# Reordering work on five engines in the mixer stage of a decoder layer: copies ahead of loads, a norm ahead of gates, pooled products ahead of a convolution

## The chip, the cores and the metric

One Trainium2 chip, all 8 cores. Each core runs the same program on one prompt of 2048 tokens and on 16 of the 128 sample tokens. The metric is device time in microseconds of the slowest core, as the median of several runs.

## The reference

One layer with D = 1024, prompt (8, 2048, 1024) and samples (128, 1, 1024):

```python
h = rmsnorm(x, g_mix); u = h @ w_in                      # 1024 -> 512 (a) + 512 (val) + 512 (gate)
glu = val * sigmoid(gate)
ya = pool_mixer(a)      # trailing means over 2/4/8/16 tokens, minus the token, a 128x128 map for each group
yb = silu(layernorm(depthwise_conv31(glu)))
x = x + concat([ya, yb]) @ w_out
x = x + cross_attn(rmsnorm(x), mk, mv)                   # 4 heads, 256 memory tokens; mk, mv = rmsnorm(mem) @ w_k, w_v
x = x + (silu(h @ w_gate) * (h @ w_up)) @ w_down         # h = rmsnorm(x), 2816 wide
y = rmsnorm(x)
```

The last 15 rows of a, the last 30 of glu, and mk and mv are outputs as well.

## The kernel before, in words

Activations lie with channels on partitions and tokens along the free axis. A core's 16 sample tokens and 2048 prompt tokens make five tiles, numbered 0 to 4, of 264, 264, 512, 512 and 512 columns (TILES). Tiles 0 and 1 share one load of x (x0); tiles 2, 3 and 4 have x1, x2 and x3. The convolution and the pooling go by quarters of 512 prompt tokens: q = 0 is tiles 0 and 1 together, q = 1, 2, 3 are tiles 2, 3, 4 (QT).

Every engine has a program written out by hand (tensor_program, scalar_program, vector_program, gpsimd_program, sync_program). An engine works through its list in order; each operation waits on semaphores named by (step, tile, chunk). So a step late in one list holds all that stands behind it there. PSUM has eight banks taken in turn (Banks.take): a new group of matmuls waits until the group eight before it was read out.

The first 180 us are the mixer stage, in which the change lies:

- x2, x3 and mem are loads by SyncE (SP), one queue. w_in, w_out, wmap and the identity are loads by GpSimd (POOL), another.
- norm_sum(key) (TensorE, L363 to L367) sums squares that ScalarE made (squares, L739) and VectorE or GpSimd added up (chunk_adds, L1071); norm_rstd (L759, L762) makes the reciprocal root with Ln and Exp; norm_rows (L1094) on VectorE multiplies. For the memory norm, key ("mem", 0), the additions are GpSimd's and the rows go to mnt; its last row also frees the buffer of mem, over which the second half of w_out is loaded (L1615).
- w_in_pair(t, j) (TensorE, value at L400, gate at L360) makes a pair of channel blocks; sigmoid(t, j) (ScalarE, L776 and L780) and gate and glu (VectorE, L1111, L1173, L1179) turn it into the convolution's input G. glu of tile 2 on copies the last 30 columns of G to its head (L1173), so it waits until the copies out of G for the quarter before have landed.
- shifted(q) (SyncE, L1717) makes those copies: eight DMAs from G to R, at four shifts, two channel blocks each; the first four need glu(t, 1), the last four glu(t, 3), and beyond q = 0 also the convolution of the quarter before. conv(q) (TensorE, L435) is 128 matmuls over R, 32 for each of four blocks; conv_copy(q) (ScalarE, L803, L805) reads its banks out.
- The samples' convolution is on GpSimd (sample_conv, L1552 to L1564), from sc; its result goes through four small copies by SyncE (L1735) and conv_sample (ScalarE, L811, L812) into tile 0, ahead of ln_squares(0).
- LayerNorm of tile t: ln_squares (ScalarE, L822), ln_sums (TensorE, L360), ln_stats and ln_centre and ln_scale (VectorE, L1199 to L1221), ln_rstd and ln_silu (ScalarE, L828, L830, L836).
- windows(q) (GpSimd, L1519) makes the trailing sums of a channel group at a time and pooled(q) (VectorE, L1189) the mean minus the token; windows of a group waits for pooled of the group before. pool_map(q) (TensorE, L424) is the 128x128 map, mapped(t) (ScalarE, L845) its scale and bias. a_halo (GpSimd, L1530) waits for pooled(q-1, 3), and a_late(2) on VectorE (L1137) waits for a_halo(1).
- w_out_part(t) (TensorE, L360) needs mapped(t) and ln_silu(t); out_adds (VectorE, L1228) adds it to x.

Behind that come the memory's keys and values, attention, and the feed-forward network, from about 230 us to the end; no line of them is touched.

Of the kernel before, what the change touches and what calls it, by code (L numbers as in the profile page):

```python
# [184 lines left out]
def build_program():  # L185
# [24 lines left out]
    id_d = din("ident", [128, 128])  # L210
# [9 lines left out]
    with ExitStack() as es:  # L220
# [125 lines left out]
        def tensor_program(e, S):  # L346
# [16 lines left out]
            def norm_sum(key):  # L363
                n = norm_cols(key)[1]
                b = bank_for("lnv", *key)
                e.wait_ge(*S.at(adder(key), *key, 7))
                e.matmul(out=bank(b)[:, 0:n], lhsT=onesf, rhs=acc[acc_of(key)][:, 0:n], start=True, stop=True).then_inc(  # L367
                    *S.up("sum", *key))
# [21 lines left out]
            def w_in_pair(t, j):  # L390
                n, h0 = TILES[t][1], hcol(t)
                rhs = [H[:, k, h0:h0 + n] for k in range(8)]
                if t == 0:
                    e.wait_ge(*S.at("w_in%d" % j))
                b = bank_for("glu", t, j)
                for k in range(8):
                    if j == 0 and t != 1:

                        e.wait_ge(*(S.at("h_scaled", k) if t == 2 else S.at("h", "n1", t, k)))
                    i = e.matmul(out=bank(b)[:, 0:n], lhsT=w_in[:, 2 * j, k, :], rhs=rhs[k], start=(k == 0), stop=(k == 7))  # L400
                i.then_inc(*S.up("v_ps", t, j))
                b = bank_for("gr" if late(t) else "sig", t, j)
                group(bank(b)[:, 0:n], [(w_in[:, 2 * j + 1, k, :], rhs[k]) for k in range(8)]).then_inc(*S.up("g_ps", t, j))
# [23 lines left out]
            def conv(q, cs=range(4)):  # L427
                for c in cs:
                    b = bank_for("cyv", QT[q][-1], c)
                    if q == 0 and c == 0:  # L430
                        e.wait_ge(*S.at("diag"))
                    e.wait_ge(*S.at("rc%d" % (c // 2), q, 3))
                    for k in range(8):
                        for h in range(4):
                            i = e.matmul(out=bank(b)[32 * h:32 * h + 32, :], lhsT=diag[:, 4 * c + h, k, :],  # L435
                                         rhs=R[:, c // 2, h, c % 2, 4 * k:4 * k + 512], start=(k == 0), stop=(k == 7))
                    i.then_inc(*S.up("conv_ps", q, c))
# [154 lines left out]
            norm_sum(("n1", 3))  # L592
            conv(0, (2, 3))
            w_in_pair(3, 0)
            w_in_pair(3, 1)
            norm_sum(("mem", 0))
            w_in_pair(3, 2)
            w_in_pair(3, 3)
            ln_sums(0)
            ln_sums(1)  # L600
            conv(1, (0, 1))
            pool_map(0)
            conv(1, (2, 3))
            w_out_part(0, range(8))
            w_out_part(1, range(8))
            ln_sums(2)
# [120 lines left out]
        def scalar_program(e, S):  # L727
# [86 lines left out]
            def ln_squares(t):  # L814
                n, y0 = TILES[t][1], 264 * (t == 1)
                for c in range(4):
                    e.wait_ge(*S.at("cyv", t, c))
                    if t == 0 and c == 0:
                        e.wait_ge(*S.at("cy_sample"))
                    if t > 0 and c == 0:  # L820
                        e.wait_ge(*S.at("ln_ps", t - 1, 1))
                    e.activation(out=sqc[:, c, 0:n], in_=cy[:, c, y0:y0 + n], func=AF.Square).then_inc(*S.up("lsq", t, c))  # L822
# [89 lines left out]
            norm_rstd(("n1", 3))  # L912
            squares(("mem", 0), 4, 8, [])
            conv_copy(0)
            for j in range(4):
                sigmoid(3, j)
            conv_sample()
            ln_squares(0)
            ln_squares(1)
            norm_rstd(("mem", 0))  # L920
            ln_rstd(0)
            ln_rstd(1)
            ln_silu(0)
            ln_silu(1)
            conv_copy(1, (0, 1))
            mapped(0)
            mapped(1)
            conv_copy(1, (2, 3))
            ln_squares(2)
            squares(("n1", 4), 0, 8, [("x3a",), ("x3b",)])  # L930
            ln_rstd(2)
# [157 lines left out]
        def vector_program(e, S):  # L1089
# [246 lines left out]
            glu(2, 3)  # L1336
            a_late(2)
            h1(3)
            for j in range(4):
                glu(3, j)  # L1340
            ln_stats(0)
# [2 lines left out]
            ln_centre(1)  # L1344
            ln_scale(0)
            ln_scale(1)
            norm_rows(("mem", 0), C_GMEM, lambda k: mnt[:, k // 2, k % 2, :], src=mem)
            pooled(1, (0, 1))
            out_adds(0, range(8))
            pooled(1, (2,))  # L1350
# [134 lines left out]
        def gpsimd_program(e, S):  # L1485
# [114 lines left out]
            e.wait_ge(*S.at("w_in3"))  # L1600
            load_w_in(5)
            windows(0)
            sample_conv((0, 1))
            a_halo(1)
            adds(("mem", 0), 1, 8)
            sample_conv((2, 3))
            e.wait_ge(*S.at("w_in5"))
            e.dma_start(out=wmap, in_=wmap_d).then_inc(*S.dma("wmap"))
            e.dma_start(out=idb, in_=id_d).then_inc(*S.dma("idb"))
            e.dma_start(out=w_out[:, 0:4], in_=w_out_d[:, 0:4]).then_inc(*S.dma("w_out0"))  # L1610
            sample_windows()
            pooled_sample()
            windows(1, (0,))
# [76 lines left out]
        def sync_program(e, S):  # L1690
# [33 lines left out]
            e.wait_ge(*S.at("w_in4"))  # L1724
            load_x(1, 1)
            e.wait_ge(*S.at("w_in5"))
            e.dma_start(out=sc[:, :, 0:30, :], in_=sc_d).then_inc(*S.dma("sc"))
            e.dma_start(out=mem, in_=mem_d).then_inc(*S.dma("mem"))
            load_x(2, 0, 1)
            shifted(0)  # L1730
            e.dma_start(out=sp[:, :, 0:15, :], in_=sp_d).then_inc(*S.dma("sp"))
            shifted(1)
            e.wait_ge(*S.at("cy_s", 3))
# [162 lines left out]
```

## Time and profile before

| | us |
|---|---|
| median of 3 runs | 953.09 |
| lowest, highest | 951.1, 986.11 |
| the profiled execution, its own time | 954.22 |
| span of its slowest core (core 6) | 952.7 |
| spans of the other cores | 937.2 to 948.7 |
| TensorE busy on core 6 | 852.2 (89%) |
| VectorE, ScalarE, GpSimd busy | 476.9, 350.5, 185.0 |

The span goes from a core's first to its last instruction. The time of the execution is 1.5 us more than the longest span. Times within the trace count from the start of the core's span.

### The profile page before, as it was taken

To read this page: it belongs to the slowest core of one execution; us is meant where nothing else is said; L and a number is where in the kernel's file an instruction comes from. 1 tells how busy PE (TensorE), PEld (TensorE's weight loads), DVE (VectorE), ACT (ScalarE), POOL (GpSimd) and SP (SyncE) were. 2 spreads that over 40 slices of the span, in tenths; PEclk is the share of its full clock that TensorE was granted. 3 is DMA by queue.
4 is the path that set the end of the run, shared out by engine and by line. 5 is a ranking of instruction groups with operands and counts; after the bars stand their busy time and mean duration, and the time that the engine had idled before them with its cause. 6 is when DMAs were issued, how large, how long until landed. Compare 5 with 4: busy or idle time off the path is not lost.

```text
span 952.7 us, 15595 instructions; the slowest of 8 cores (937.2 to 952.7 us)
## 1 busy us (share of the span) xinstructions
PE 852.2 (89%) x5269; PEld 461.6 (48%) x5338; DVE 476.9 (50%) x889; ACT 350.5 (37%) x689; POOL 185.0 (19%) x233
## 2 busy tenths in 40 slices
PE   3868778899998989979899989999999999999984
PEld 2623336344645344434344457444585447644563
DVE  5548355555676754645654353223333334245755
ACT  3534483638616745523432131111111110114563
POOL 2037625323204544010011100000001000000340
PEclk9988879999999999989999999999999999999997
DMA  8894874085598424655754930800007100000323
GB/s 171 207 229 55 151 163 69 13 139 99 120 170 172 75 34 78 111 92 100 142 89 81 164 67 2 166 1 0 1 1 138 29 1 1 1 1 1 133 89 136
DMA packets 29228, 83.16 MB, mean 87 GB/s; under 512 B 3680, under 2 KB 18272, under 8 KB 26464
## 3 DMA queue, kind: packets, MB, share of 16 engines
q0 software_dynamic: 10368, 49.98, 29.9%
q1 hardware_dynamic: 18784, 32.20, 14.5%
q8 instruction: 45, 0.74, 0.3%
q14 instruction: 31, 0.25, 0.1%
HBM read 111.13 MB, written 12.12 MB: 129 GB/s over the span
## 4 chain that ended last, share of the span: by engine, by line
PE 68%; DMA 11%; DVE 7%; ACT 5%; issue 5%; POOL 2%; SPq 1%; DVEq 0%; ACTq 0%; POOLq 0%
PE ps L360 63%; DMA arena<-arena 3%; DMA arena<-w_in 3%; DVE arena L1071 2%; DVE arena L1094 2%; DMA arena<-w_out 2%; POOL arena L1071 2%; PE ps L435 1%; ACT arena L869 1%; DMA arena<-x 1%; DMA arena<-ck 1%; PE ps L367 1%; DMA arena<-cv 1%; ACT arena L739 1%; ACT L759 1%
## 5 line engine op out<-in xcount | busy, mean ns | idle before, releaser
L360 PE MATMUL ps<-arena 128*128 128x512 bf16 (+3 forms) x4122 | 748.5, 340 | 42.0 <-DVE arena L1179 10.7
L360 PEld LDWEIGHTS ps<-arena 128*128 128x128 bf16 x4184 | 403.4, 99 | 376.7 <-issue 66.4
L1434 DVE TENSOR_TENSOR arena<-ps,arena 128x512 bf16<-128x512 f32 (+1 forms) x110 | 64.3, 587 | 212.3 <-PE ps L360 184.6
L1009 ACT ACTIVATE arena<-ps 128x512 f32<-128x512 f32 (+1 forms) x110 | 56.0, 512 | 304.7 <-PE ps L360 304.3
L1244 DVE TENSOR_TENSOR arena<-arena,ps 128x512 f32<-128x512 f32 (+1 forms) x160 | 93.1, 584 | 63.9 <-PE ps L360 61.1
L739 ACT ACTIVATE arena<-arena 128x512 f32<-128x512 f32 (+2 forms) x152 | 80.2, 560 | 94.3 <-DVE arena L1071 56.0
L1071 DVE TENSOR_TENSOR arena<-arena 128x512 f32<-128x512 f32 (+1 forms) x94 | 61.7, 656 | 27.2 <-ACT arena L739 14.2
L1071 POOL TENSOR_TENSOR arena<-arena 128x512 f32<-128x512 f32 (+1 forms) x42 | 51.4, 1224 | 47.2 <-ACT arena L739 33.9
L1519 POOL TENSOR_TENSOR arena<-arena 128x526 f32<-128x526 f32 (+3 forms) x40 | 44.8, 1120 | 77.0 <-DVE arena L1189 36.3
L1083 POOL TENSOR_TENSOR arena<-arena 128x512 f32<-128x512 f32 x16 | 20.3, 1308 | 188.0 <-ACT arena L762 188.0
L1580 POOL DMA_DIRECT2D arena<-w_ffn x22 | 11.7, 546 | 218.3 <-PE ps L360 209.5
L869 ACT ACTIVATE arena<-ps,arena 128x256 bf16<-128x256 f32 x64 | 35.2, 560 | 21.8 <-DVE arena L1275 21.8
L1094 DVE SCALAR_TENSOR_TENSOR arena<-arena 128x512 bf16<-128x512 f32 (+2 forms) x64 | 41.5, 710 | 1.7 <-ACT arena L762 1.7
L400 PE MATMUL ps<-arena 128*128 128x512 bf16 (+1 forms) x154 | 34.0, 353 | 8.3 <-DVE arena L1094 8.0
L367 PE MATMUL ps<-arena 128*128 128x512 f32 (+2 forms) x30 | 15.3, 594 | 24.4 <-DVE arena L1071 22.1
L1264 DVE TENSOR_REDUCE arena<-ps 128x2 f32<-128x512 f32 x32 | 21.7, 687 | 28.6 <-PE ps L360 28.6
L1228 DVE TENSOR_TENSOR arena<-arena,ps 128x512 f32<-128x512 f32 (+1 forms) x40 | 22.8, 582 | 25.7 <-PE ps L360 25.7
L435 PE MATMUL ps<-arena 128*32 128x512 bf16 x512 | 34.3, 432 | 0.3 <-ACT arena L845 0.2
L1237 DVE TENSOR_TENSOR arena<-arena,ps 128x512 f32<-128x512 f32 x32 | 21.4, 685 | 16.0 <-PE ps L360 15.6
L400 PEld LDWEIGHTS ps<-arena 128*128 128x128 bf16 x160 | 16.2, 102 | 24.7 <-issue 15.2
L759 ACT ACT_TABLE_LOAD x11 | 14.1, 1283 | 29.4 <-PE ps L367 29.4
L435 PEld LDWEIGHTS ps<-arena 128*32 128x32 bf16 x512 | 15.2, 108 | 18.7 <-issue 9.1
(128 smaller groups left out, 476.6 us busy)
## 6 DMA issues: line engine op xcount, KB each, us to landing
arena<-w_ffn POOLq DMA_DIRECT2D x22, 768.0 KB, 11.8
arena<-arena SPq DMA_DIRECT2D x32, 270.0 KB, 9.4
arena<-ck POOLq DMA_DIRECT2D x16, 512.0 KB, 6.9
arena<-cv POOLq DMA_DIRECT2D x16, 512.0 KB, 7.0
arena<-x SPq DMA_DIRECT2D x6, 1024.0 KB, 9.5
y<-arena SPq DMA_DIRECT2D x6, 1024.0 KB, 4.0
arena<-w_in POOLq DMA_DIRECT2D x6, 512.0 KB, 6.9
arena<-x SPq DMA_DIRECT2D x2, 1056.0 KB, 8.8
```

What stands on the lines that cost most here:

```text
L360: ins = e.matmul(out=out, lhsT=l, rhs=r, start=(i == 0), stop=(i == n - 1))
L367: e.matmul(out=bank(b)[:, 0:n], lhsT=onesf, rhs=acc[acc_of(key)][:, 0:n], start=True, stop=True).then_inc(*S.up("sum", *key))
L400: i = e.matmul(out=bank(b)[:, 0:n], lhsT=w_in[:, 2 * j, k, :], rhs=rhs[k], start=(k == 0), stop=(k == 7))
L435: i = e.matmul(out=bank(b)[32 * h:32 * h + 32, :], lhsT=diag[:, 4 * c + h, k, :], rhs=R[:, c // 2, h, c % 2, 4 * k:4 * k + 512], start=(k ...
L739: e.activation(out=sq[:, k % 2, 0:n], in_=mem[:, k, :] if key[0] == "mem" else xs(k, c0, n), func=AF.Square).then_inc(*S.up("sq", *key, k))
L869: e.activation(out=pr[p_slot(n)][:, h * 256:(h + 1) * 256], in_=bank(B_("ex", n, h // 2 * 2 + 1))[:, (h % 2) * 256:(h % 2) * 256 + 256], f ...
L1009: e.activation(out=fsg[:, i_step % 2, 0:n], in_=bank(B_("silu", bk, t, j))[:, 0:n], func=AF.Silu).then_inc(*S.up("silu", bk, t, j))
L1071: e.tensor_tensor(out=t[:, 0:n], in0=sq[:, 0, 0:n] if k == 1 else t[:, 0:n], in1=sq[:, k % 2, 0:n], op=ALU.add).then_inc(*S.up(name, *key, k))
L1094: e.scalar_tensor_tensor(out=dst(k), in0=src[:, k, c0:c0 + n] if src else xs(k, c0, n), scalar=col(gain + k), in1=acc[acc_of(key)][:, 0:n] ...
L1244: e.tensor_tensor(out=x, in0=x, in1=bank(B_("xf", bk, t, d))[:, 0:n], op=ALU.add).then_inc(*S.up("xf", bk, t, d))
L1434: e.tensor_tensor(out=inter[i_tile % 2][:, j, 0:n], in0=bank(B_("inter", bk, t, j))[:, 0:n], in1=fsg[:, i_step % 2, 0:n], op=ALU.mult).the ...
L1519: e.tensor_tensor(out=dst[:, lo:527], in0=src[:, lo:527], in1=src[:, lo - sh:527 - sh], op=ALU.add).then_inc(*(S.up("win", q, g) if last e ...
```

## The change

Only orders are changed; no operation is added or taken away.

- SyncE: shifted(0) goes ahead of the loads of sc, x2 and mem, and x2 goes ahead of mem.
- GpSimd: the issue of wmap, the identity and the first half of w_out goes ahead of the samples' convolution.
- The memory norm: TensorE's sum goes ahead of w_in_pair(3, 1), ScalarE's root ahead of the sigmoids of tile 3, VectorE's rows ahead of glu(3, ...). ScalarE's sigmoid(3, 3) goes behind ln_squares(0).
- TensorE: conv(1) is one piece, behind pool_map(0). ScalarE: mapped(0) and mapped(1) go ahead of ln_silu(0) and ln_silu(1), and conv_copy(1) is one piece behind these.

```diff
@@ tensor_program @@
             w_in_pair(3, 0)
+            norm_sum(("mem", 0))
             w_in_pair(3, 1)
-            norm_sum(("mem", 0))
             w_in_pair(3, 2)
             w_in_pair(3, 3)
             ln_sums(0)
             ln_sums(1)
-            conv(1, (0, 1))
             pool_map(0)
-            conv(1, (2, 3))
+            conv(1)
             w_out_part(0, range(8))
@@ scalar_program @@
             conv_copy(0)
-            for j in range(4):
-                sigmoid(3, j)
+            norm_rstd(("mem", 0))
+            sigmoid(3, 0)
+            sigmoid(3, 1)
+            sigmoid(3, 2)
             conv_sample()
             ln_squares(0)
+            sigmoid(3, 3)
             ln_squares(1)
-            norm_rstd(("mem", 0))
             ln_rstd(0)
             ln_rstd(1)
+            mapped(0)
+            mapped(1)
             ln_silu(0)
             ln_silu(1)
-            conv_copy(1, (0, 1))
-            mapped(0)
-            mapped(1)
-            conv_copy(1, (2, 3))
+            conv_copy(1)
             ln_squares(2)
@@ vector_program @@
             h1(3)
+            norm_rows(("mem", 0), C_GMEM, lambda k: mnt[:, k // 2, k % 2, :], src=mem)
             for j in range(4):
                 glu(3, j)
...
             ln_scale(1)
-            norm_rows(("mem", 0), C_GMEM, lambda k: mnt[:, k // 2, k % 2, :], src=mem)
             pooled(1, (0, 1))
@@ gpsimd_program @@
             windows(0)
+            e.wait_ge(*S.at("w_in5"))
+            e.dma_start(out=wmap, in_=wmap_d).then_inc(*S.dma("wmap"))
+            e.dma_start(out=idb, in_=id_d).then_inc(*S.dma("idb"))
+            e.dma_start(out=w_out[:, 0:4], in_=w_out_d[:, 0:4]).then_inc(*S.dma("w_out0"))
             sample_conv((0, 1))
             a_halo(1)
             adds(("mem", 0), 1, 8)
             sample_conv((2, 3))
-            e.wait_ge(*S.at("w_in5"))
-            e.dma_start(out=wmap, in_=wmap_d).then_inc(*S.dma("wmap"))
-            e.dma_start(out=idb, in_=id_d).then_inc(*S.dma("idb"))
-            e.dma_start(out=w_out[:, 0:4], in_=w_out_d[:, 0:4]).then_inc(*S.dma("w_out0"))
             sample_windows()
@@ sync_program @@
             e.wait_ge(*S.at("w_in5"))
+            shifted(0)
             e.dma_start(out=sc[:, :, 0:30, :], in_=sc_d).then_inc(*S.dma("sc"))
+            load_x(2, 0, 1)
             e.dma_start(out=mem, in_=mem_d).then_inc(*S.dma("mem"))
-            load_x(2, 0, 1)
-            shifted(0)
             e.dma_start(out=sp[:, :, 0:15, :], in_=sp_d).then_inc(*S.dma("sp"))
```

## Rows read from the trace of the kernel before

**Rows 1.** Spans and granted clock of two of the eight cores.
```profile
core 5: 948.7 us, clock 0.964
core 6: 952.7 us, clock 0.958
```
**Rows 2.** Waits within VectorE, TensorE and GpSimd, core 6, 60 to 140 us: timeline (start, length, engine, line, operation, idle before).
```profile
68.21 0.18 DVE L1173 COPY arena<-arena 128x30 bf16<-128x30 bf16 x1 [6.67 <-DMA arena<-arena]
69.33 11.34 PE L360 MATMUL ps<-arena 128*128 128x512 bf16 x40 [9.21 <-DVE arena L1179]
70.72 2.57 POOL L1519 TENSOR_TENSOR arena<-arena 128x524 f32<-128x524 f32 x2 [6.85 <-DVE arena L1189]
```
**Rows 3.** The chain that ended last, core 6, 100 to 150 us: two DMAs on it.
```profile
108.86 8.32 DMA arena<-arena
133.18 14.95 DMA arena<-w_out
```
**Rows 4.** Timeline of SyncE's queue, core 6.
```profile
39.77 0.68 SPq L1727 DMA_DIRECT2D arena<-sc  x1
41.16 2.22 SPq L1698 DMA_DIRECT2D arena<-x  x2
43.54 14.43 SPq L1717 DMA_DIRECT2D arena<-arena  x8
```
**Rows 5.** Line L1698 from 39 to 46 us: the two loads of x2, issue to landing.
```profile
DMA to landing us min/median/max: 14.5/17.3/20.1
```
**Rows 6.** Line L1717 at 86.2 us: two copies of shifted(1), 270 KB each.
```profile
L1717 SPq DMA_DIRECT2D arena<-arena x2: 633/634/636, 85.8 to 86.5; - x2
DMA to landing us min/median/max: 7.9/8.7/9.6
```
**Rows 7.** Timeline of GpSimd, core 6.
```profile
75.64 1.03 POOL L1552 TENSOR_TENSOR arena<-arena 128x496 f32<-128x496 f32 x1
...
105.88 0.62 POOL L1608 DMA_DIRECT2D arena<-wmap  x1 [0.15 <-issue]
...
155.24 1.47 POOL L1071 TENSOR_TENSOR arena<-arena 128x512 f32<-128x512 f32 x1 [0.20 <-POOL arena L1071]
...
157.94 3.67 POOL L1519 TENSOR_TENSOR arena<-arena 128x524 f32<-128x524 f32 x3 [0.20 <-POOL arena L1519]
```
**Rows 8.** Timeline of VectorE, core 6.
```profile
91.26 8.69 DVE L1094 SCALAR_TENSOR_TENSOR arena<-arena 128x512 bf16<-128x512 f32 x8 [1.74 <-ACT arena L762]
...
120.73 1.46 DVE L1213 TENSOR_TENSOR arena<-arena 128x264 f32<-128x264 f32 x4
...
129.38 3.25 DVE L1094 SCALAR_TENSOR_TENSOR arena<-arena 128x256 bf16<-128x256 f32 x8
...
170.66 6.18 DVE L1094 SCALAR_TENSOR_TENSOR arena<-arena 128x512 bf16<-128x512 f32 x8
```
**Rows 9.** Timeline of TensorE, core 6.
```profile
118.08 0.61 PE L360 MATMUL ps<-arena 128*128 128x264 bf16 x4 [2.56 <-ACT arena L812]
...
124.73 5.79 PE L435 MATMUL ps<-arena 128*32 128x512 bf16 x64
...
148.37 14.35 PE L360 MATMUL ps<-arena 128*128 128x264 bf16 x103 [3.58 <-DMA arena<-w_out]
```
**Rows 10.** Timeline of ScalarE, core 6.
```profile
121.74 1.28 ACT L759 ACT_TABLE_LOAD   x1
123.03 0.47 ACT L759 ACTIVATE arena<-ps,arena 128x256 f32<-128x256 f32 x1
...
128.43 4.09 ACT L836 ACTIVATE arena<-arena 128x264 bf16<-128x264 f32 x8
...
134.91 3.82 ACT L845 ACTIVATE arena<-ps,arena 128x264 bf16<-128x264 f32 x8
...
142.40 2.18 ACT L822 ACTIVATE arena<-arena 128x512 bf16<-128x512 f32 x4
```
**Rows 11.** Timeline of TensorE, core 5: its wait that answers to the one of rows 2.
```profile
66.55 10.82 PE L360 MATMUL ps<-arena 128*128 128x512 bf16 x40 [5.37 <-DVE arena L1179]
```

## The prediction

> **What bounds the kernel now.** I read the spans of the cores first, since the slowest sets the time: core 6 takes 952.7 us, core 5 948.7 [rows 1]. The change lies in the first 180 us, so I read there the chain that ended last, and then each engine's timeline for the idle time ahead of an instruction. No engine bounds this stage; TensorE waits in turn for one of the others. On core 6 VectorE stands 6.67 us ahead of its copy of G's tail, until the shifted copies have landed, and TensorE 9.21 us behind it; GpSimd's windows stand for 6.85 us too [rows 2]. Later TensorE waits 2.56 us for the samples' convolution (conv_sample), which hangs on four small copies, of which the last was issued at 108.86 and landed 8.32 us later [rows 3, 9]. Then 3.58 us for the second half of w_out, whose load took 14.95 us from its issue at 133.18; that issue waits for the memory norm's last row [rows 3, 9]. I follow the changed order on core 6 up to h1(4), the norm of the last tile, which begins at 170.66 [rows 8]. Whatever lies behind it starts on events, not at a time of day, and is untouched, so I carry the gain there to the end.
>
> **Copies first.** SyncE came free at 39.77 [rows 4]; glu(1, 3) was done soon after, so the eight copies can be issued from there. Alone on the queue a fourth copy landed 9.6 us after its issue, and two that were issued 0.7 us apart landed 2.4 us apart, at 85.8 + 7.9 = 93.7 and 86.5 + 9.6 = 96.1 [rows 6]. So the first four are there at 39.8 + 1.9 + 9.6 = 51.3 and the last at 51.3 + 4 × 2.4 = 61. VectorE comes to its copy at 68.21 - 6.67 = 61.5, and the wait is gone: 6.7 us for VectorE, and for GpSimd's windows behind it. What is late next are the loads. From 39.77 to the landing of x2's first half at 41.2 + 14.5 = 55.7, 3008 KB came in (sc, mem and that half, 960 + 1024 + 1024 KB by their shapes), 190 KB a us [rows 4, 5]. In the new order 1984 KB (sc and that half) follow on the copies, 10.4 us: 61 + 10.4 = 71.4 if nothing overlaps, and about 62 if loads and copies run as mixed as before, when x2 was there before the last copy was. The first copies, issued at 43.54, and x2's second half, landed at 61.7, did overlap, so I take 66. The squares of tile 3 are wanted by VectorE at 66.2 (6.7 earlier than before); two of them take 1.1 us. So x2's first half costs from 65.1 on, but GpSimd gives up 1.9 us anyway (next paragraph), and up to 67 it costs nothing on top. Bounds: 0 to 4.4 us; I take 0.
>
> **Three issues ahead of the samples' convolution.** On GpSimd's list they stand before sample_conv; each took up to 0.62 us [rows 7], so 1.9 us. GpSimd's chain (sample_conv, a_halo(1), the memory norm's additions) began at 75.64 [rows 7]; it now begins at 75.6 - 6.7 + 1.9 = 70.8. Behind it stand a_late(2), the squares of mem and, on ScalarE behind these, norm_rstd(n1, 3), and so h1(3), which began at 91.26 [rows 8]. It moves by 4.8, to 86.5. sc is there well before 70.8, if x2 is there at 66, and mem is wanted at 78.
>
> **Memory's norm ahead.** h1(3) takes 8.7 us [rows 8], so the first gates' products end at 99.3 (104.1 before), and norm_sum(mem) stands behind them, 0.6. Ln and Exp take 0.9 us and need no table load, since Ln's table is still in from tile 3's norm; the load that stood ahead of them, 1.28 us [rows 10], comes later, ahead of ln_rstd(0). VectorE's eight rows take 3.25 us [rows 8], up to 4.6 beside a busy GpSimd (by the ratio 8.69 to 6.18 of h1(3) and h1(4)): glu(3, 0) is done at 106 to 107. TensorE doesn't feel it, as the bank it frees is wanted by the last gates' group, at 109.5. Cost on the path 0; up to 1 if VectorE is slower. GpSimd's convolution ends at 105.9 - 4.8 = 101.1, the last small copy is issued 3 us later, at 104.1. It took 8.32 us with w_out's first half under way beside it [rows 3]; that load is over long before now. Bounds for it: 2.4 us, the time between two landings of far larger copies [rows 6], and 8.3. I take 5: 109.1. TensorE ends tile 3's gates at 111.2, which now sets ln_sums(0): 118.08 [rows 9] becomes 111.2, a gain of 6.9. With 8.3 it is 112.4 and then ln_squares(0) and sigmoid(3, 3) queue behind it: 2 us less.
>
> **Pooled products ahead.** ln_sums(0) to (1) run 111.2 to 115. VectorE has glu(3, 3) done at 113, then ln_stats(0), ln_centre(0), ln_stats(1) at some 1.46 each [rows 8]: 117.4. The eight pool_map groups take banks that these free, so they end at 117.6. ln_rstd(1) takes 1 us: 118.5, and behind it on ScalarE is mapped(0), which frees the bank for the first block of conv(1): that begins at 119.0, after TensorE sat nearly idle for 4 us. This is a new wait. conv(1)'s 128 matmuls take 7.0 us if they run at full clock and at most 2 × 5.79 = 11.6 by the row of half of them [rows 9]; I take 9: 128.0. ScalarE meanwhile: mapped 3.82, table load 1.28, ln_silu 4.09, conv_copy(1) some 4.8 [rows 10], from 118.5 to 132.5. w_out_part begins at 128.3 and has 32 products done at 132, where before it was 144.8 (148.37 - 3.58). w_out's second half is issued at about 108 now and lands by 123 even with 14.95, so that wait is gone: group 33 goes from 148.4 to 132, 16 us.
>
> **What is given back.** ln_squares(2) takes 2.18 from 132.5. Tile 4's squares and GpSimd's additions behind it took from 144.6 to 156.7 [rows 7, 10], 12.1: they end at 146.9, while TensorE is done with w_out_part and ln_sums(2) at about 144.5. Then GpSimd must do windows(1, 3), which ended 4.9 us after the additions (161.6) [rows 7]: 151.8, pooled(1, 3) to 152.6, ln_scale(2) 3.4 us to 156.1. h1(4) begins at about 156.3 instead of 170.66: the gain on core 6 is 14.3, and GpSimd and ScalarE, which hid behind w_out's load, are the bound that keeps it from 16.
>
> A table switch, by the Trainium skill (ScalarE: Activation LUTs, What ACT_TABLE_LOAD costs), is the load of 1283 ns and a drain of some 1380 more. Here the load is 1.28 us and the next activation starts 1.29 after it began [rows 10], so the trace disagrees with the second part. By the page, one more switch (ln_silu's) would stand on ScalarE's new path, and the gain would be 12.9.
>
> **Sum.** Core 6: 952.7 - 14.3 = 938.4. Core 5 waited only 5.37 us where core 6 waited 9.21 [rows 2, 11]. If the rest is the same it gains 3.8 less, and I allow 1.3 less for waits that may be shorter there too: 9.2, to 939.5. It is then the slowest. The profiled execution took 954.22 for a span of 952.7; with the same 1.5 the new one is 941.0. The median of the runs shown, 953.1, is 1.1 below the profiled one. I leave this inside the range and say 941.
>
> **Rivals.** (A) Part of it is lost in the new waits: x2 at 69 instead of 66 (2 us), the small copies at 8.3 (2 us), conv(1) at 11 instead of 9 us (2 us), VectorE's rows (1 us). For it: TensorE's slow conv rows, and a wait on TensorE moved and not removed. Against it: each has slack beside it. Each of two or three is paid: 941 + 6 = 947.
> (B) More: VectorE's wait falls by all of TensorE's 9.2 us (TensorE then runs the 40 matmuls of rows 2 faster, 8.5 for 11.34), and conv(1) takes 7. For it: those rows. Against: VectorE, not TensorE, sets the pace behind them. 941 - 7 = 934.
> (C) The other side: the loads of x2 starve behind the copies. VectorE, TensorE and ScalarE all come to stand on squares of tile 3, one for one. It decides once x2's first half lands past 67 + 13 = 80, which eats the whole gain, at 1984 KB in 19 us or more, 104 KB a us. For it: copies alone run at 270/2.4 = 113 KB a us, the lowest rate in the rows. Against it: the loads themselves ran at 190 and more. Landing at 83 gives 957. The Trainium skill says that on each DMA engine descriptors are consumed in ring order (DMA: Bandwidth & Descriptors, Queues, rings and completion order); by that strictly the loads wait for all eight copies. As worked out above from rows, that is a landing at 71.4 and 4.4 us of the gain, 945, which lies inside A; the trace shows an overlap instead [rows 4, 5]: the first copy of 43.54 was under way while x2 still came in.
> (D) The reordering changes nothing that counts, since another core is slowest by something else later on: 950 to 953. Against it: all cores have the same stage.
>
> **Chances.** Forecast (937 to 944) 0.50, A 0.24, B 0.10, C 0.06, D 0.10. The range for 8 in 10 is 934 to 950. Two per cent, about what a measurement of this kernel tells from no change, is 19 us, or 934 and 972. Faster than that is the outer part of B, 0.06; slower the far end of C, 0.02; within it 0.92.
>
> **What would show it.** Right: no idle time at VectorE's L1173 for a DMA near 61 us; h1(3) near 86 us; ln_sums(0) near 111; no wait for w_out; a wait of TensorE ahead of conv(1) near 119 for ScalarE's L845; h1(4) near 156, waiting on GpSimd and not on TensorE. Wrong: squares of tile 3 (L739) that wait for x beyond 67 us, a small copy that lands beyond 110, or a new wait behind 180 us that takes the gain again.

## The result and the profile after

| | before | after |
|---|---|---|
| median, us (4 runs each, side by side) | 952.88 | 946.25 |
| lowest, highest of after | | 945.87, 946.64 |
| ratio after/before, 95% interval | | 0.9927 [0.9907, 0.9948] |
| the profiled execution, its own time | 954.22 | 946.31 |
| span of the slowest core | 952.7 (core 6) | 944.8 (core 3) |
| mean span of the eight cores | 943.6 | 937.8 |

The change gains 6.6 us. 941.0 was forecast (a gain of 12), with 934 to 950 as the range; the narrower band that got half of the chances, 937 to 944, does not hold 946.25. A second measurement of the same kernel (e5, below) gave 943.52, ratio 0.9906 [0.9887, 0.9926]: 9.5 us, inside that band. Any kernel here has some executions in which cores of one half of the chip show a lower granted clock and the time is some per cent longer, and 986.11 of before is taken for one; the ratios, and all figures over several executions below, leave them out.

The spans of the cores after the change (span, mean granted TensorE clock) answer to [rows 1]:

```profile
core 3: 944.8 us, clock 0.964
core 5: 939.5 us, clock 0.966
core 6: 941.8 us, clock 0.964
```

Core 6 gained 10.9 us, core 5 9.2; core 3, which took 945.9 before, gained 1.1 and is now the slowest.

The timeline of core 6 after the change (start, duration, engine, line, operation, and in brackets the idle time ahead with what ended it). The change shifts line numbers by one or two: L810, L811 and L844 here are L811, L812 and L845 of before.

```profile
62.91 0.40 DVE L1173 COPY arena<-arena 128x30 bf16<-128x30 bf16 x1 [0.55 <-DVE arena L1111]
...
64.24 10.48 PE L360 MATMUL ps<-arena 128*128 128x512 bf16 x40 [3.30 <-DVE arena L1179]
...
66.74 1.15 ACT L738 ACTIVATE arena<-arena 128x512 f32<-128x512 f32 x2 [4.81 <-DMA arena<-x]
...
70.62 0.59 POOL L1604 DMA_DIRECT2D arena<-wmap  x1
...
87.60 8.69 DVE L1094 SCALAR_TENSOR_TENSOR arena<-arena 128x512 bf16<-128x512 f32 x8 [1.76 <-ACT arena L761]
...
101.54 3.34 DVE L1094 SCALAR_TENSOR_TENSOR arena<-arena 128x256 bf16<-128x256 f32 x8 [5.26 <-ACT arena L761]
...
102.30 2.43 SPq L1735 DMA_DIRECT2D arena<-arena  x4
...
107.42 0.60 ACT L779 ACTIVATE arena<-ps 128x512 f32<-128x512 f32 x1 [2.86 <-PE ps L360]
107.92 0.25 ACT L810 ACTIVATE arena<-arena 128x64 f32<-128x64 f32 x1
...
110.16 0.63 POOL L1615 DMA_DIRECT2D arena<-w_out  x1
...
113.23 0.61 PE L360 MATMUL ps<-arena 128*128 128x264 bf16 x4 [1.15 <-ACT arena L821]
...
118.92 9.18 PE L435 MATMUL ps<-arena 128*32 128x512 bf16 x128 [1.21 <-ACT arena L844]
...
128.03 16.30 PE L360 MATMUL ps<-arena 128*128 128x264 bf16 x135
...
144.94 1.47 POOL L1071 TENSOR_TENSOR arena<-arena 128x512 f32<-128x512 f32 x1 [0.20 <-POOL arena L1071]
...
146.06 5.28 DVE L1213 TENSOR_TENSOR arena<-arena 128x512 f32<-128x512 f32 x4
...
148.08 4.39 POOL L1519 TENSOR_TENSOR arena<-arena 128x524 f32<-128x524 f32 x3 [0.20 <-POOL arena L1519]
...
153.18 3.40 DVE L1221 TENSOR_TENSOR arena<-arena 128x512 f32<-128x512 f32 x4
...
156.50 4.20 DVE L1094 SCALAR_TENSOR_TENSOR arena<-arena 128x512 bf16<-128x512 f32 x5
```

Read it against [rows 2, 3, 7, 8, 9]. VectorE's copy no longer waits for a DMA (6.67 before), and TensorE behind it waits 3.30 instead of 9.21. The samples' convolution (L810) follows on a sigmoid and not on its copies. TensorE waits 1.21 us ahead of conv(1) for mapped(0), and runs 135 matmuls from 128.03 in one piece: the 3.58 us for w_out are gone. GpSimd's additions end at 146.41, its windows(1, 3) at 152.5, and h1(4) begins at 156.50 instead of 170.66.

The same marks on all eight cores, from the timelines of each profiled execution (start of VectorE's first instruction of the step, us):

| | h1(3), mean | first out_adds, mean | h1(4), mean | h1(4), earliest and latest core | span behind h1(4), mean | the same, least and most |
|---|---|---|---|---|---|---|
| before | 87.2 | 137.9 | 164.6 | 160.5, 170.7 | 779.0 | 774.5, 784.1 |
| after | 87.3 | 129.4 | 156.7 | 155.5, 158.0 | 781.1 | 775.3, 787.2 |

So the mean core gained 7.9 us at h1(4), not core 6's 14.2 (the cores' gains run from 4.6 to 14.2). What lies behind the mark differs by some ten us between the cores of one execution, before and after alike; its mean over the cores is steady, between 778.9 and 781.7 in all fourteen profiled executions here (before, after, e1 to e12).

The cores go in pairs: 0 and 1, 2 and 3, 4 and 5, 6 and 7. Over 145 executions on record, before and changed, the two spans of a pair differ by 9.0 us in the mean and the means of two pairs by 2.6; which core of a pair is the slower one changes from execution to execution. Behind the mark the difference is mostly TensorE's waits for loads: the cached keys and values of the samples (ck, cv) and the weights of the feed-forward network (w_ffn). These are its waits behind the mark in the kernel after (what for: us in total, times, longest), first core 0, whose part behind the mark takes 782.4 us, then core 1, with 775.3:

```profile
PE ps L535 <- DMA arena<-ck: 5.6, 2, 2.8
PE ps L554 <- DMA arena<-cv: 3.0, 1, 3.0
PE ps L360 <- DMA arena<-w_ffn: 2.1, 2, 1.1
```

```profile
PE ps L535 <- DMA arena<-ck: 3.3, 2, 2.1
PE ps L554 <- DMA arena<-cv: 0.4, 1, 0.4
```

Core 0 waits 10.7 us for loads and core 1 3.7. Over the eight cores of the fourteen profiled executions these waits run from 3.2 to 14.3 us, and a line through the 112 points puts the part behind the mark at 773 us plus these waits (slope 1.0, correlation 0.84). What the two cores of a pair share, so that one of them gets its loads late, no run here shows.

A smaller part is the clock of TensorE. Core 3 gained 10.3 us at the mark (167.9 to 157.6) and lost 9.2 behind it: 4.3 of them between h1(4) and its first row maxima of attention, the rest in the feed-forward network and at the end. The table of stretches for this part of core 3 (stretch, its length; busy us of PE, PEld, DVE, ACT, POOL with their instructions; granted clock; DMA share; GB/s), first of the kernel before, then of the one after:

```profile
168.00:276.00 108.00, 103.14 (x782) 53.61 (x781) 66.45 (x118) 58.28 (x96) 27.52 (x31) 0.98 0.64 108
...
239.00:247.00 8.00, 8.00 (x64) 6.03 (x63) 7.52 (x15) 4.63 (x10) 0.00 (x0) 1.00 0.23 72
```

```profile
157.60:270.00 112.40, 107.75 (x783) 55.03 (x782) 66.29 (x119) 58.78 (x96) 27.65 (x31) 0.94 0.61 104
...
165.00:173.00 8.00, 8.00 (x46) 3.08 (x48) 1.67 (x6) 2.48 (x3) 1.06 (x1) 0.75 0.00 0
...
229.00:237.00 8.00, 8.00 (x47) 4.99 (x46) 6.26 (x10) 1.96 (x5) 0.00 (x0) 0.81 0.39 94
...
232.00:233.00 1.00, 1.00 (x6) 0.39 (x5) 1.00 (x2) 0.00 (x0) 0.00 (x0) 0.81 0.01 0
```

The same 782 and 783 matmuls keep TensorE busy 4.6 us longer, at a granted clock of 0.94 instead of 0.98, with VectorE, ScalarE and GpSimd as busy as before. No new wait stands there. Two things make the difference. Behind the waits for h1(4) the clock stood at 0.50, which is 1.2 GHz, for 3.4 us longer than before. And for 15 us, from 227 to 242, it reads 0.81 in stretches of a single microsecond too, with TensorE busy, where before it had 1.00 in the like stretch: a level of its own, neither 1.2 nor 2.4 GHz. Half of 3.4 us and 0.19 of 15 make the 4.6. Core 2, the other one of the pair, has the same 0.81 in the same microseconds; the other six cores have 1.00 there. Core 4 passes the whole part at 0.98 in 107.9 us. The traces don't tie this to the change: in e5, the same kernel, no core has the 0.81 there and this part takes 107.9 to 109.7 us on all eight, and yet core 3's part behind the mark is 787.0 again, with 11.1 us of waits for loads. Why the clock fell on this pair stays open.

### The profile page after: what moved, and what is told of

Read it like the earlier page. It is cut to its first block, busy times and chain, and to the rows that moved or that the text cites. A ratio compares the mean times of both kernels' runs of the same rounds, so it can differ in the third digit from the quotient of the medians.

```text
span 944.8 us, 15664 instructions; the slowest of 8 cores (930.8 to 944.8 us)
## 1 busy us (share of the span) xinstructions
PE 852.8 (90%) x5338; PEld 458.9 (49%) x5338; DVE 482.3 (51%) x889; ACT 350.5 (37%) x689; POOL 185.6 (20%) x233
## 4 chain that ended last, share of the span: by engine, by line
PE 69%; DVE 8%; ACT 7%; DMA 6%; issue 5%; POOL 4%; DVEq 0%; ACTq 0%; POOLq 0%; SPq 0%
PE ps L360 63%; DMA arena<-x 2%; DVE arena L1094 2%; POOL arena L1071 2%; DVE arena L1071 2%; DMA arena<-w_in 2%; PE ps L435 1%; PE ps L400 1%; ACT arena L868 1%; ACT arena L738 1%; PE ps L367 1%; DMA arena<-cv 1%; DMA arena<-ck 1%; POOL arena L1519 1%; DVE arena L1252 1%
## 5 line engine op out<-in xcount | busy, mean ns | idle before, releaser
L400 PE MATMUL ps<-arena 128*128 128x512 bf16 (+1 forms) x160 | 37.1, 363 | 8.1 <-DVE arena L1094 8.0
L435 PE MATMUL ps<-arena 128*32 128x512 bf16 x512 | 32.2, 413 | 4.3 <-DVE arena L1179 3.2
```

## The experiments

All ratios are against the kernel before, timed side by side. "Mark" is the mean over the cores of the start of h1(4): 164.6 before, 156.7 after. The theory under test from the first results on: the parts lie on one chain, and each removes a wait that another part lays bare; the rival was that they add up.

**e1: the copies alone.**

```diff
             e.wait_ge(*S.at("w_in5"))
+            shifted(0)
             e.dma_start(out=sc[:, :, 0:30, :], in_=sc_d).then_inc(*S.dma("sc"))
+            load_x(2, 0, 1)
             e.dma_start(out=mem, in_=mem_d).then_inc(*S.dma("mem"))
-            load_x(2, 0, 1)
-            shifted(0)
```

> The kernel before with one part of the change: on SyncE the shifted copies of quarter 0 go ahead of the loads of sc, x2 and mem. My theory: VectorE's wait for the copies near 61 us goes on all cores (it was some 0.9 us on four of them, 3 on three, 6.7 on core 6) and nothing behind it gives it back, so h1(4) begins 2.4 us earlier in the mean of the cores (164.6 before, so 162.2) and by 5 to 7 us on the latest core; the time falls by 2 to 5 us, to 948 to 951. Rival (the loads starve behind the copies): x2's squares start after 68 us and h1(4) is as late as before or later, the time 953 or more. Rival (all of the change's gain is here): the time is 946 to 947.

Measured: 952.23, ratio 0.9976 [0.9945, 1.0008]; mark 163.3, latest core 165.6 instead of 170.7. The wait at the copy is gone on every core, but the mean mark moves by only 1.3 us. TensorE's wait behind that copy is 3.3 us on all eight cores now; before it was 9.2 on core 6, 5.3 to 5.8 on three cores and 3.3 to 3.5 on four, so for half of the cores, one of each pair, there was nothing to win. That is less than I expected (a mark of 162.2, 948 to 951 us).

**e2: the memory norm alone** (norm_sum, norm_rstd, norm_rows ahead, sigmoid(3, 3) behind ln_squares(0)).

> The kernel before with the memory norm's part alone: its sum ahead of w_in_pair(3, 1), its root ahead of tile 3's sigmoids, its rows ahead of glu(3, 0), and sigmoid(3, 3) behind ln_squares(0). The SyncE and GpSimd orders stay as before. My theory: TensorE's 2.62 us wait for the memory's Ln and its wait for w_out's second half (1 to 4 us by core) both go, since that load is issued some 20 us earlier; the small copies' wait of 2.5 us stays. h1(4) begins 4 to 6 us earlier in the mean of the cores (159 to 160.5); the time falls by 4 to 6 us, to 947 to 949. Rival: the rows ahead of the gates cost VectorE and TensorE 3 to 4 us there and eat it: the time stays within 2 us of before.

Measured: 954.80, ratio 0.9999 [0.9977, 1.0021]; mark 164.3. I missed: I had expected a mark of 159 to 160.5. The timeline of its core 6 says why:

```profile
106.05 0.56 POOL L1612 DMA_DIRECT2D arena<-w_out  x1
...
117.51 0.26 ACT L811 ACTIVATE arena<-arena 128x64 f32<-128x64 f32 x1 [5.55 <-DMA arena<-arena]
...
134.00 0.38 PE L424 MATMUL ps<-arena 128*128 128x264 bf16 x1 [7.03 <-ACT arena L805]
```

The samples' convolution now stands ahead of the last sigmoid, and its copies, with w_out's first half issued beside them, come 5.55 us late; sigmoid(3, 3) and the LayerNorm queue behind it. Further on pool_map's seventh group waits 7.03 us for conv_copy, which stands behind eight ln_silu on ScalarE. w_out is there early, but nobody comes for it early.

**e3: the pooled products alone.**

```diff
             ln_sums(1)
-            conv(1, (0, 1))
             pool_map(0)
-            conv(1, (2, 3))
+            conv(1)
```

(and mapped ahead of ln_silu, conv_copy(1) in one piece, as in the change)

> The kernel before with the last part alone: pool_map(0) ahead of an undivided conv(1), mapped(0) and mapped(1) ahead of ln_silu(0), conv_copy(1) in one piece. My theory: it is worth nothing by itself, since w_out's second half, issued behind the memory norm's last row, still ends last: h1(4) within 1 us of before in the mean of the cores, the time within 1.5 us of before. There is a new wait of some 1 us at TensorE ahead of conv(1). Rival (this part carries the gain of the block from the LayerNorm sums to w_out, 5.8 us in my sum): the time is 947 to 949. Rival (the new wait costs): 955 or more.

Measured: 954.15, ratio 0.9998 [0.9979, 1.0017]; first out_adds 133.1 instead of 137.9, mark 165.0, worth nothing as expected. Its core 6:

```profile
127.37 0.61 POOL L1613 DMA_DIRECT2D arena<-w_out  x1 [16.62 <-DVE arena L1092]
128.83 3.77 PE L360 MATMUL ps<-arena 128*128 128x264 bf16 x32
...
140.01 14.01 PE L360 MATMUL ps<-arena 128*128 128x264 bf16 x104 [7.41 <-DMA arena<-w_out]
```

w_out_part begins earlier, has its 32 products of the first half, and waits 7.41 us for the second half, whose issue hangs on the memory norm. The gain of one wait is the length of the next.

**e9: the early issue of wmap, the identity and w_out's first half alone** (the GpSimd hunk of the change).

> The kernel before with one part alone: GpSimd's issue of wmap, the identity and the first half of w_out ahead of the samples' convolution. My theory: the last small copy lands some 5 us after its issue, not 9, so conv_sample starts 2 to 4 us earlier (110 in the mean of the cores, 112.8 before), but GpSimd's chain, and h1(3) behind it, comes 1 to 1.9 us later and TensorE reaches ln_sums(0) later by as much: h1(4) within 1.5 us of before (163 to 166), the time within 2 us. So the part that is worth 4 us in the changed kernel is worth nothing alone. Rival: it is worth the same alone, and the time is 948 to 950.

Measured: 954.91, ratio 1.0013 [0.9988, 1.0039]; mark 166.1. The first rows are of its core 6's timeline; the second fence is its view of DMA issues between 98 and 112 us (issues, KB of one, median us from issue to landing):

```profile
111.52 0.60 ACT L780 ACTIVATE arena<-ps 128x512 f32<-128x512 f32 x1 [2.85 <-PE ps L360]
112.01 0.25 ACT L811 ACTIVATE arena<-arena 128x64 f32<-128x64 f32 x1
```

```profile
arena<-arena SPq DMA_DIRECT2D x4, 8.0 KB, 1.7
```

The four small copies land in 1.7 us, where they took 6.4 before. There was little to win: in ScalarE's old order the fourth sigmoid of tile 3 stands ahead of conv_sample and waits for TensorE, here until 111.52, and before the change ScalarE waited for the copies only 0.3 to 3.1 us behind it (1.3 in the mean, 0.99 on core 6). I had put conv_sample's start down to the landing; it is mostly the order. And there was a cost: GpSimd's chain and h1(3) behind it came at 90.6 in the mean instead of 87.2, 3.4 us later and not the 1 to 1.9 that I expected, so conv_sample came later too, at 114.9 instead of 112.8. That this edit and that of the memory norm need each other is how I read it (in e2 the copies were late by 5.55 us, here they are early for nothing); the two without the rest were not run.

**e6, e7, e8: the change without one part.** e6 puts SyncE's old order back, e7 the three issues behind sample_conv((2, 3)), e8 the second convolution in two halves around pool_map(0) with conv_copy(1, (0, 1)) ahead of mapped(0).

e6: 

> The changed kernel with SyncE's old order (sc, mem and x2 ahead of the shifted copies of quarter 0). My theory now: the parts work on one chain and only together: memory's norm alone and the pooled products alone gave nothing. The copies are the one part that is worth the same alone and on top of the others: h1(4) begins 1 to 3 us later than in the changed kernel in the mean of the cores, the time is 2 to 4 us above it. Rival (copies first are the precondition of all the rest): the time is back at before.

e7: 

> The changed kernel with GpSimd's issue of wmap, the identity and the first half of w_out back behind the samples' convolution. In the run of the memory norm alone the samples' small copies landed some 11 us after their issue with that load beside them, in the changed kernel 5 us. My theory: they land 8 to 11 us after their last issue again, at 111 to 114 us, ln_squares(0) and sigmoid(3, 3) queue behind them, and h1(4) begins 1 to 4 us later than in the changed kernel, although GpSimd saves 1.9 us; the time is 1 to 4 us above it. Rival (the early issue only costs GpSimd its 1.9 us, and the landing has slack): h1(4) is up to 2 us earlier.

e8: 

> The changed kernel with the old order of conv(1), pool_map(0), mapped, ln_silu and conv_copy(1). In the run of the memory norm alone it took 19.2 us from ln_rstd(1) to the squares of tile 4, in the changed kernel 15.9, since the second half of conv(1) waits for pool_map's last group and that for conv_copy. My theory: h1(4) begins 3 us later than in the changed kernel (2 to 4), the time is 2 to 4 us above it, although alone this part was worth nothing. Rival (worth nothing here too, as ScalarE's list has the same work in either order): within 1 us.

| | median | ratio [95%] | mark | lost against e5 in us, at the mark |
|---|---|---|---|---|
| e6, without the copies | 946.36 | 0.9930 [0.9907, 0.9952] | 159.3 | 2.8, 3.1 |
| e7, without the early issue | 947.92 | 0.9952 [0.9936, 0.9969] | 160.1 | 4.4, 3.9 |
| e8, without pooled ahead | 947.34 | 0.9948 [0.9933, 0.9963] | 158.7 | 3.8, 2.5 |

All three came as the chain theory wants: alone, e1, e9 and e3 move the mark by +1.3, -1.5 and -0.4 us (a loss is negative); taken out of the whole, the same parts cost 3.1, 3.9 and 2.5. With the memory norm's +0.3 (e2) the four parts alone sum to -0.3 us at the mark, and the whole gives 7.9 to 8.3. The parts don't add up. The intervals of the three overlap, so their order among themselves is not settled, and that of e6 overlaps with e5's too. The memory norm was not taken out of the whole.

e6 also shows that a long wait for the copies is not a property of core 6: with SyncE's old order TensorE waits 3.30 us there in that execution, and 7.9 to 9.0 on cores 0, 3 and 7.

Core 6 of e7, timeline, then its DMA issues between 95 and 115 us; last the same view of the kernel after:

```profile
102.09 0.56 POOL L1610 DMA_DIRECT2D arena<-w_out  x1
...
114.51 0.26 ACT L810 ACTIVATE arena<-arena 128x64 f32<-128x64 f32 x1 [6.81 <-DMA arena<-arena]
```

```profile
arena<-w_out POOLq DMA_DIRECT2D x2, 1024.0 KB, 12.7
...
arena<-arena SPq DMA_DIRECT2D x4, 8.0 KB, 8.7
```

```profile
arena<-arena SPq DMA_DIRECT2D x4, 8.0 KB, 2.2
```

Beside a load of 1 MB on the other queue the small copies take 8.7 us, without it 2.2. On all eight cores it is 4.6 to 8.7 against 1.7 to 2.2. The Trainium skill (DMA: Bandwidth & Descriptors, Queues, rings and completion order) says that each DMA engine takes turns between the queues with work, a packet at a time; these rows agree in kind, since the copies advance during the load but late. And core 6 of e8, where pool_map waits as in e2:

```profile
128.04 0.38 PE L424 MATMUL ps<-arena 128*128 128x264 bf16 x1 [7.58 <-ACT arena L805]
```

**e5: the kernel after once more**, beside e6 to e8.

> The changed kernel itself, once more, beside the three that each undo one part. Every theory: 0.992 to 0.994 of before; h1(4) begins at 156 to 158 us in the mean of the cores.

Measured: 943.52, ratio 0.9906 [0.9887, 0.9926]; mark 156.2, slowest span 942.9 (core 3 again), mean span 936.7. At the mark it is within 0.5 us of the first profile; the mean behind it is 780.5.

**e10: w_out's first half late instead of early**, on top of the change: is it the place on GpSimd or the traffic?

```diff
             windows(0)
-            e.wait_ge(*S.at("w_in5"))
-            e.dma_start(out=wmap, in_=wmap_d).then_inc(*S.dma("wmap"))
-            e.dma_start(out=idb, in_=id_d).then_inc(*S.dma("idb"))
-            e.dma_start(out=w_out[:, 0:4], in_=w_out_d[:, 0:4]).then_inc(*S.dma("w_out0"))
             sample_conv((0, 1))
...
             sample_conv((2, 3))
+            e.wait_ge(*S.at("w_in5"))
+            e.dma_start(out=wmap, in_=wmap_d).then_inc(*S.dma("wmap"))
+            e.dma_start(out=idb, in_=id_d).then_inc(*S.dma("idb"))
...
+            e.dma_start(out=w_out[:, 0:4], in_=w_out_d[:, 0:4]).then_inc(*S.dma("w_out0"))
```

The last line stands just ahead of the issue of w_out's second half.

> The changed kernel, but wmap and the identity are issued behind the samples' convolution, as before, and the first half of w_out just ahead of its second half, behind windows(1, 0). It tells apart the two things that the early issue did: taking a MB off the DMA engines while the small copies are under way, and costing GpSimd 1.9 us. If it is the traffic that counts: conv_sample starts at 106 to 108, and h1(4) is at or up to 1 us ahead of the changed kernel's (155.5 to 156.5), not 160 as with the issue back in its old place. If the place as such counted, it would be at 159 to 161. Time 941 to 944.

Measured: 947.05, ratio 0.9916 [0.9887, 0.9944]; conv_sample at 107.9 as after the change, mark 157.3. Moving the load past the copies does for conv_sample what issuing it early does: it is the traffic. And it is the megabyte: wmap (128 KB) and the identity are still issued beside the small copies, and these land in 2.1 to 2.6 us. GpSimd's 1.9 us for the three issues don't show as a gain (h1(3) 87.1 against 87.3). The time is above the 941 to 944 that I expected, and no better than the kernel after's. The price is paid elsewhere: on seven of eight cores TensorE now waits for w_out's second half, as on its core 6:

```profile
136.41 12.69 PE L360 MATMUL ps<-arena 128*128 128x264 bf16 x103 [2.04 <-DMA arena<-w_out]
```

**e4: all of tile 3's windows ahead of tile 4's additions**, on top of the change. The forecast named GpSimd as the bound of its last step.

```diff
-            pooled(1, (0, 1))
+            pooled(1, (0, 1, 2))
             out_adds(0, range(8))
-            pooled(1, (2,))
@@ gpsimd_program @@
-            windows(1, (1, 2))
+            windows(1, (1, 2, 3))
             adds(("n1", 4), 1, 8)
-            windows(1, (3,))
```

> The changed kernel, and on top GpSimd makes all of windows(1) before the additions for tile 4's norm, with pooled(1, 2) on VectorE ahead of out_adds(0). This takes GpSimd's 6 us of windows from the path from norm_sum(n1, 4) to h1(4), the place where I say the change's gain of 16 us at w_out was cut to 14. My theory: h1(4) begins some 4 us earlier than in the changed kernel (156.7 in the mean of the cores, so 152.7), and the time falls by 2 to 4 us below the changed kernel's, to 942 to 944. Rival (TensorE's own work, not h1(4), is what comes last there): h1(4) earlier but the time within 1 us of the changed kernel's 946.

Measured: 941.06, ratio 0.9854 [0.9827, 0.9881]; mark 152.6. Core 6:

```profile
144.08 1.47 POOL L1071 TENSOR_TENSOR arena<-arena 128x512 f32<-128x512 f32 x1 [0.20 <-POOL arena L1071]
145.20 2.70 DVE L1213 TENSOR_TENSOR arena<-arena 128x512 f32<-128x512 f32 x4
...
147.82 0.68 DVE L1189 SCALAR_TENSOR_TENSOR arena<-arena 128x512 bf16<-128x512 f32 x1
148.42 2.52 DVE L1221 TENSOR_TENSOR arena<-arena 128x512 f32<-128x512 f32 x4
...
150.87 6.99 DVE L1094 SCALAR_TENSOR_TENSOR arena<-arena 128x512 bf16<-128x512 f32 x8
```

Behind the additions nothing of GpSimd's is left, pooled(1, 3) runs as soon as VectorE is free, and the mark is 4.1 us earlier than after the change. VectorE's four ln_centre (L1213) take 2.70 us instead of the 5.28 beside GpSimd's windows; before the change GpSimd was through with them 2.6 us earlier, and they took 2.49:

```profile
164.24 2.49 DVE L1213 TENSOR_TENSOR arena<-arena 128x512 f32<-128x512 f32 x4
```

e4's interval lies just below those of e5 and of the first comparison, so it beats the kernel after. It has the lowest time of all kernels here, but e11 and e12, with intervals that overlap with its own, may be as fast.

**e11: e4 and e10 together.**

> Both together: windows(1) done before tile 4's additions (that run gave h1(4) at 152.6 and 941.1 us) and w_out's first half late. My theory: as the windows run, less up to 1 us: h1(4) at 151.6 to 152.6, time 939.5 to 941.5. Rival: w_out's two halves, now behind one another, land too late for w_out_part(0) (needed from 128 us on): TensorE waits there and the time is above 943.

Measured: 942.27, ratio 0.9872 [0.9827, 0.9916]; mark 154.1. Not better than e4, and behind the 939.5 to 941.5 that I expected: its rival's waits are there, if not its 943. TensorE waits for w_out on six of eight cores, by 0.3 to 2.3 us.

**e12: e11, with tile 4's additions on VectorE** between the additions of w_out_part(1), and h1(4) ahead of ln_scale(2).

> The run before this one, and on top the additions for tile 4's norm on VectorE, one behind each out_adds(1), and h1(4) ahead of ln_scale(2). My theory: TensorE's 2.2 us wait ahead of norm_sum(n1, 4) goes, and h1(4) begins at 148 to 150, 3 us earlier; the time is 936.5 to 939. Rival (TensorE's own work bounds from there on, or ln_silu(2), now later, is missed): h1(4) earlier but the time within 1 us of the run before this one.

Measured: 942.00, ratio 0.9879 [0.9839, 0.9918]; mark 152.5. I missed by some 3 to 5 us. Its core 4, the latest at the mark:

```profile
130.18 3.76 PE L360 MATMUL ps<-arena 128*128 128x264 bf16 x32 [0.86 <-DMA arena<-w_out]
...
136.71 14.36 PE L360 MATMUL ps<-arena 128*128 128x264 bf16 x104 [2.77 <-DMA arena<-w_out]
...
157.23 7.00 DVE L1094 SCALAR_TENSOR_TENSOR arena<-arena 128x512 bf16<-128x512 f32 x8 [1.22 <-ACT arena L761]
```

w_out's halves are late by 3.6 us together; the additions and the norm then wait for w_out_part's own pace. That is not all of the miss: on the four cores without a wait for w_out h1(4) comes at 150.0 to 153.3, where I expected 148 to 150, and on core 2, one of them, it too waits 1.23 us for ScalarE's root (L761), behind ln_rstd(2) in ScalarE's list. The move off GpSimd was not tried on top of e4, so what it is worth without the late load is open.

## Why the prediction was right, and where it was off

**The steps up to h1(4), on core 6.** The place and the mechanism were as forecast:

| step | forecast | after |
|---|---|---|
| VectorE at its copy, no wait | 61.5 | 62.91 |
| squares of x2's first half | 66 | 66.74 |
| h1(3) | 86.5 | 87.60 |
| glu(3, 0) done | 106 to 107 | 106.0 |
| last small copy issued, time to land | 104.1, 5 | 104.7, 2.2 |
| TensorE behind ln_sums(1) | 115 | 113.8 |
| TensorE's waits ahead of conv(1) | 4 | 2.7 |
| conv(1) | 119.0, 9 us | 118.92, 9.18 us |
| GpSimd's additions end | 146.9 | 146.41 |
| windows(1, 3) end | 151.8 | 152.5 |
| h1(4) | 156.3 | 156.50 |

**The step that failed** is the last: "Whatever lies behind it starts on events, not at a time of day, and is untouched, so I carry the gain there to the end", and with it that core 5 "is then the slowest". Two things were wrong in it. The gain of core 6 was that core's in that execution: its wait for the copies was 9.21 us, where one core of each pair waited 3.3 to 3.5, and I looked at core 5 alone beside it, which with 5.37 was the late one of its pair too. The mean gain at the mark is 7.9 us in place of 14.3. And the part behind the mark is not a constant that goes with a core. Core 6's went from 782.0 to 785.3, core 5's from 784.1 to 781.5, core 3's from 778.0 to 787.2, with 3.2 us more of TensorE's waits for loads (7.7 to 10.9) and 4.3 us in the entry to attention, by the granted clock. In the mean of the cores the step held to some 2 us (779.0 to 781.1). Core 5's forecast span of 939.5 is what it took, but by two errors that cancel: it gained 6.6 at the mark and not 9.2. That its span is right is luck. The time is the worst of eight sums of a mark and a part behind it. The latest mark fell by 12.7 us, the mean by 7.9, and the time by 6.6 and 9.5 in two measurements. The mean mark after (156.7) and the longest part seen before (784.1) make 940.8, and 942.3 with the 1.5 around the span; with after's own longest part, 787.2, it is 945.4. The second measurement lies in between and the first 0.9 above. The mean span, over ten executions of before and five of after timed beside each other (e5), fell by 7.5 us (944.2 to 936.7), close to what the mean mark says.

**Terms that were mis-sized but cancelled.** x2's first half landed at 66.6 for a forecast of 66, but not as the sum has it. The sum gave the loads 190 KB a us and let them overlap with the copies. On core 6 the last copy landed at 61.8, sc at 64.0 and x2's first half at 66.6, in the order of their issue, and the bytes a us say the same (stretches of 3 us, GB/s last):

```profile
57.00:60.00 3.00, 2.95 (x15) 1.35 (x14) 1.28 (x3) 1.96 (x4) 0.43 (x1) 1.00 1.16 131
...
63.00:66.00 3.00, 1.76 (x7) 0.77 (x8) 2.79 (x5) 0.00 (x0) 1.91 (x4) 0.86 1.05 406
```

So the loads came for the greater part behind the copies, nearer to the strict order of rival C than to the overlap that I read from [rows 4, 5], and then at twice the rate that I gave them: 4.8 us behind the last copy instead of 10.4. The two errors cancel. The small copies were taken at 5 us between bounds of 2.4 and 8.3; they take 2.2, below the lower bound, and conv_sample follows on the sigmoid ahead of it. I also booked the three early issues on GpSimd as a cost of 1.9 us and priced the emptied DMA engines at 2 us; e7 shows 3.9 us at the mark for the part as a whole. VectorE came to its copy at 62.9 and h1(3) at 87.6, 1.1 to 1.4 late.

**Table load.** By the Trainium skill (ScalarE: Activation LUTs, What ACT_TABLE_LOAD costs) the gain was to be 12.9 on core 6; the trace's 1.28 us for a load gave 14.3, and the mark moved by 14.2. More direct is the load itself: it began at 121.94 and the next activation at 123.23, so the second part of that cost does not show here either.

**The rivals.** (A) gave 947 and the first measurement 946.25, but not by its losses: x2 came at 66.7, not 69; the small copies in 2.2 us, not 8.3; conv(1) took 9.18, not 11; VectorE's rows 3.34. None was paid. (B) fell: TensorE's 40 matmuls behind the copy took 10.48 us and conv(1) 9.18, not 8.5 and 7. (C) fell: x2's first half was there by 66.74 although it was issued, and for the greater part moved, behind the eight copies, far from the 80 at which it decides. (D) had the right mechanism, another core decides, with the wrong price: 950 to 953 lies outside the first measurement's runs (945.87 to 946.64) and the second's median, as the whole change is worth more than that core's luck. I should have given this mechanism, at 944 to 947, the largest chance.

## What to carry to other kernels

The time of a kernel on eight cores is the worst of eight sums: take the gain at a mark from the mean over the cores, not from the core that happens to be the slowest, and compare the cores in pairs: here one core of each pair waits longer for its loads, and which one changes from execution to execution. Ask of each edit which wait it lays bare: here three of the parts were worth nothing alone (within 0.3%) and 2.8 to 4.4 us each in the whole, the lowest of these within the noise of a measurement. And a few KB that something waits for should not share the DMA engines with a megabyte that nobody needs yet: move the big load ahead of them or behind them.

## What the runs showed of the hardware

- Four copies of 8 KB within SBUF landed in a median of 1.7 to 2.2 us with no load beside them (the kernel after), in 2.1 to 2.6 us beside a load of 128 KB on another queue (e10), and in 4.6 to 8.7 us with a load of 1 MB behind that one (e7).
- The two cores of a pair (0 and 1, 2 and 3, 4 and 5, 6 and 7) differ in their spans by 9.0 us in the mean of 145 executions, the means of two pairs by 2.6. Behind h1(4), in fourteen profiled executions, 3.2 to 14.3 us of a core's time are TensorE's waits for loads.
- With copies within SBUF on the queue, core 6 moved 115 to 131 GB/s (45 to 60 us of the kernel after); with loads behind them, 406 (63 to 66).
- Four VectorE operations with both inputs in SBUF (L1213) took 5.28 us beside GpSimd's windows, 2.70 with only the end of an addition of GpSimd's beside them (e4), and 2.49 with GpSimd idle (before). The Trainium skill (SBUF — State Buffer, SBUF: two separate sides) says that such an operation and one of GpSimd lock each other out of a shared pair of ports; the three rows agree.
- TensorE's granted clock was 0.81 in every microsecond from 229 to 241 on cores 2 and 3 of one execution, with the engine busy, and 1.00 there on the other six; with the whole entry to attention at 0.94 instead of 0.98, core 3's TensorE was busy 4.6 us longer. Behind idle time it was 0.50, as from 163 to 169 on core 3.
